# Input chunks requested by TensorE's progress, and an earlier place for two combinations, in an encoder block on eight cores

## The edit

SyncE asks for input chunk k, from the fourth on, only after TensorE has ended its matmuls over chunk k - 3; the weight pieces and tiles behind it in the queue's order wait with it. `chunk_done` counts the chunks whose key and value passes are over. Besides, in the folded steps from the second to the last but one, `folded_output` for "ga second" and "gb second" now stands ahead of the low parts of `A12`, `S2` and `a` of the next step.

```diff
+LEAD = 3
...
+        chunk_done = sem("chunk_done")
...
             def load_input(k):
+                if k >= LEAD:
+
+                    sp.wait_ge(chunk_done, k - LEAD + 1)
                 sp.dma_start(xt[:, k, :], x_t[k]).then_inc(xt_in[k], 16)
...
                 merge_lo(j - 1)
+                folded_output(j, "ga second")
+                folded_output(j, "gb second")
                 operand_lo(j + 1, "A12")
                 operand_lo(j + 1, "S2")
-                folded_output(j, "ga second")
                 operand_lo(j + 1, "a")
-                folded_output(j, "gb second")
                 operand_lo(j + 1, "S4")
                 operand_lo(j + 1, "S3")
...
                         if k == KD - 1:
                             ins.then_inc(tile_done, 1)
+                    if k < KD - LEAD:
+                        ins.then_inc(chunk_done, 1)
```

## The program it belongs to

```python
h = rms_norm(x, norm_g[l])                                  # x: (1, 4096, 1024)
proj = jnp.einsum('bsd,de->bse', h, w_in[l])                # 1024 -> 4352 columns
q, k, v, z_a, u_b, z_b, g_a, g_b = jnp.split(proj, offsets, axis=-1)
attn = windowed_gqa(q, k, v, attn_sink[l]) * jax.nn.silu(z_a)
y_a = jnp.einsum('bsc,cd->bsd', attn, w_branch_a[l])
pool = multiscale_pool(u_b, pool_w[l], pool_scale[l]) * jax.nn.silu(z_b)
y_b = jnp.einsum('bsc,cd->bsd', pool, w_branch_b[l])
merged = jax.nn.sigmoid(g_a) * y_a + jax.nn.sigmoid(g_b) * y_b
x = x + jnp.einsum('bsd,de->bse', merged, w_out[l])
return rms_norm(x, final_norm_g)
```

## Baseline

| | us |
|---|---|
| time, median of 3 runs | 339.06 (338.37 to 339.81) |
| the profiled execution's own time | 340.23 |
| its span on the slowest core (core 0) | 338.1 |
| spans of cores 1 to 7 | 334.2, 334.3, 336.5, 336.0, 334.5, 334.2, 336.2 |
| TensorE busy on core 0 | 326.4 (97%) |
| VectorE busy | 251.0 (74%) |
| ScalarE busy | 190.3 (56%) |
| transfers on SyncE's queue | 36.29 MB |

### One profiled run, no edit

One profiled execution on the slowest core, in us unless ns is written; L12 is line 12 of the kernel. 1 busy time (PEld: TensorE's weight loads), 2 busy tenths in 40 slices (PEclk: granted clock), 3 DMA queues, 4 the chain that ended last, 5 costly groups with the idle time before them and its releaser, 6 DMA issues.

```text
span 338.1 us, 4971 instructions; the slowest of 8 cores (334.2 to 338.1 us)
## 1 busy us (share of the span) xinstructions
PE 326.4 (97%) x1822; PEld 281.6 (83%) x1822; DVE 251.0 (74%) x445; ACT 190.3 (56%) x364; POOL 46.6 (14%) x46
## 2 busy tenths in 40 slices
PE   8799999999999999999999999989999999999992
PEld 4588878889898998988778899979989899888882
DVE  2498279757698989988789988999797866613445
ACT  3698097436687877787497435545545453311222
POOL 2003100000203527157330000000000000000010
PEclk9899999999999999999999999999999999999998
DMA  7956123221101042011793131356070546300113
GB/s 154 306 165 251 62 65 114 72 76 65 46 18 62 11 125 62 15 57 64 250 268 105 63 124 63 120 193 221 30 248 9 181 125 196 115 2 0 56 68 124
DMA packets 13207, 36.79 MB, mean 109 GB/s; under 512 B 1664, under 2 KB 3328, under 8 KB 13184
## 3 DMA queue, kind: packets, MB, share of 16 engines
q1 hardware_dynamic: 12896, 36.29, 33.6%
q10 hardware_dynamic: 288, 0.20, 0.2%
HBM read 34.38 MB, written 2.10 MB: 108 GB/s over the span
## 4 chain that ended last, share of the span: by engine, by line
PE 84%; DVE 6%; issue 3%; DMA 3%; ACT 1%; SPq 1%; POOLq 0%; POOL 0%; ACTq 0%; DVEq 0%
PE bank L1501 18%; PE bank L1503 18%; PE bank L1502 18%; PE bank L1655 5%; PE bank L1658 5%; PE bank L1657 5%; PE bank L1623 3%; PE bank L1534 3%; DMA arena_f<-in_x_t 3%; DVE w_lo L981 2%; PE bank L1608 2%; PE bank L1636 2%; PE bank L1635 2%; PE bank L1610 2%; PE bank L1536 1%
## 5 line engine op out<-in xcount | busy, mean ns | idle before, releaser
L1501 PE MATMUL bank<-h_hi,w_hi 128*128 128x512 f32 (+1 forms) x192 | 69.9, 364 | 0.1
L1502 PE MATMUL bank<-h_lo,w_hi 128*128 128x512 f32 (+1 forms) x192 | 68.8, 358 | 0.0
L1503 PE MATMUL bank<-h_hi,w_lo 128*128 128x512 f32 (+1 forms) x192 | 68.8, 358 | 0.0
L972 DVE TENSOR_TENSOR w_lo<-raw,w_hi 128x1024 fp32r<-128x1024 f32 (+1 forms) x33 | 40.7, 1242 | 21.9 <-ACT w_hi L610 21.9
L1655 PE MATMUL bank<-h_hi,w_hi 128*128 128x256 f32 x144 | 40.6, 282 | 1.4 <-DVE arena_f L1053 1.4
L1501 PEld LDWEIGHTS bank<-h_hi,w_hi 128*128 128x128 f32 x192 | 36.2, 188 | 5.8 <-DVE w_lo L972 0.8
L1503 PEld LDWEIGHTS bank<-h_hi,w_lo 128*128 128x128 f32 x192 | 36.2, 188 | 5.7
L1658 PE MATMUL bank<-h_hi,w_lo 128*128 128x256 f32 x144 | 40.7, 282 | 0.0
L1657 PE MATMUL bank<-h_lo,w_hi 128*128 128x256 f32 x144 | 40.6, 282 | 0.0
L1502 PEld LDWEIGHTS bank<-h_lo,w_hi 128*128 128x128 f32 x192 | 36.2, 189 | 4.7
L610 ACT ACTIVATE w_hi<-raw 128x1024 fp32r<-128x1024 f32 (+1 forms) x33 | 31.2, 959 | 14.6 <-PE bank L1503 14.5
(11 more groups left out here) (176 smaller groups left out, 725.4 us busy)
## 6 DMA issues: line engine op xcount, KB each, us to landing
raw<-in_w_in SPq DMA_DIRECT2D x31, 512.0 KB, 4.3
raw<-in_w_ab SPq DMA_DIRECT2D x8, 512.0 KB, 3.8
raw<-in_w_out SPq DMA_DIRECT2D x8, 512.0 KB, 4.3
arena_f<-in_x_t SPq DMA_DIRECT2D x8, 384.0 KB, 9.5
arena_f<-in_x_t SPq DMA_DIRECT2D x4, 512.0 KB, 5.2
arena_f<-in_x SPq DMA_DIRECT2D x4, 512.0 KB, 5.7
out<-arena_f SPq DMA_DIRECT2D x6, 256.0 KB, 2.0
raw<-in_w_in SPq DMA_DIRECT2D x8, 128.0 KB, 8.0
```

The lines of the kernel that those rows point to most:

```text
L972: nc.vector.tensor_tensor(w_lo[:, tile_slot(t), 0:n], raw[:, w % RAWS, 0:n], w_hi[:, tile_slot(t), 0:n].bitcast(F32), ALU.subtract).then_i ...
L1501: nc.tensor.matmul(dst, a[0], b[0], start=start, stop=False)
L1502: nc.tensor.matmul(dst, a[0], b[1], start=False, stop=False)
L1503: return nc.tensor.matmul(dst, a[1], b[0], start=False, stop=stop)
```

## Timing with the edit

Slower: a run takes 0.7% more time than it did.

The changed kernel took 341.44 us in the median of 11 runs, the kernel before 339.4 us in the median of 11; the ratio is 1.007 (95% interval 1.0051 to 1.0089). It is slower by 0.7%. In some executions of these kernels, that of 375.53 us here among them, cores ran at a mean granted clock near 0.8 or 0.9 and took some 350 us or more; the ratios leave such executions out. The profiled execution took 340.99 us, with spans of 334.5, 337.0, 338.8, 333.3, 338.5, 334.7, 334.8 and 333.6 us on cores 0 to 7: core 2 is now the slowest, and core 0, which was the slowest before, went from 338.1 to 334.5.

What follows compares the result with a forecast made beforehand. TensorE was taken to bound the kernel almost everywhere; 3.8 us at most on core 0, less a remaining gap and the next cores (336.5), gave about 3 us off 339.06: 336.2 us, range 334.4 to 339.2.

Steps and rivals of the forecast that it cites:

- the fourth chunk "just fits": Head: fourth chunk, requested at 9.3 us, wanted near 14 us; 3.3 us plus 0.93 us of ScalarE fits, perhaps leaving a few tenths.
- The slower way that it named: Head: fourth chunk needs 9.5 us, lands near 18.8; TensorE idles about 4 us, clock falls; about 342 us; slower outcomes 0.12.
- The gap in the head that was to be won: Core 0's head: 2.10 us idle for the third chunk plus 1.7 us of lower clock, about 3.8 us in all.
- 3 us of gain: Whole kernel: 3.8 us at most on core 0, less a remaining gap and the next cores (336.5), about 3 us.
- The folded steps: said to be worth nothing: Folded steps: new order gains nothing; TensorE's only wait, 1.4 us at 283.63 us, is in the last step, left unchanged.
- spare time: Folded steps: VectorE has spare time behind the three low parts; no size given.

## Afterwards

### Why the prediction was wrong

A time of 336.2 us was forecast (334.4 to 339.2), faster; the kernel became slower, 341.44 us against 339.4 us. **The main cause is that the paced chunks are requested too late.** With the lead changed from three chunks to five, and nothing else, the kernel took 337.22 us and not 341.44; with the pacing alone, without the new order, it took 342.39 us (ratio to the kernel before 1.0143, 1.0077 to 1.0209). What the late requests cost were waits of 0.4 to 1.2 us for paced chunks on seven of the eight cores and, on three of them, 0.6 to 1.0 us for the sum of squares behind them.

*The step that failed: the fourth chunk "just fits".* The prediction took it that the fourth chunk, requested when TensorE ends the first, comes just in time: it set a landing of 3.3 us plus 0.93 us of ScalarE against 4.7 us between the request and TensorE's need. But 3.3 us is the shortest of eight landings on one core. After the change the median landing was 4.4 to 5.4 us, by core: less than the 7.7 to 9.9 us with all chunks in flight, but not the best case. The other side of the comparison was too large as well: a lead of three chunks is counted from the end of one chunk, so it leaves two chunks of TensorE's work, 4.2 us on core 4, before the requested one is wanted. ScalarE had the chunk only after 4.2 us and needs about 1 us more before TensorE can start, so TensorE waited 1.01 us. The page "SBUF — State Buffer" of the Trainium skill, section "The DMA setup-cost knee", fits a transfer's time as about 2 us plus its bytes at 436 GB/s. An estimate from this page for 384 KB is 2.9 us; the traces show 3.3 us at best before the change, 3.0 us after it, and then 4.4 to 5.4 in the median, and the measurement decides. Weight pieces and the other cores' loads are under way at the same time; how much of the difference they make is not measured.

*What the step left out.* It looked at the fourth chunk only. Each of the five paced chunks has the same race. Before, the eighth was at ScalarE at about 22.2 us on core 4 and its matmuls began at 27.20 us, and the chunks that lay ready also fed the sum of squares. After the change it came at 27.48 us on this core, so that TensorE waited 1.07 us for it and 0.97 us for the sum of squares ten microseconds later. The granted clock of 0.67 and 0.91 (means of four microseconds each from 38 us), which followed on this core, took 1.7 us more.

*The slower way that it named is what happened,* late requests with gaps and, on some cores, a lower clock, though in several waits of 0.4 to 1.2 us and not in one of 4 us. It forecast 342 us for it and gave all slower outcomes 0.12. That 342 lies so near to 341.44 is in part luck: its own terms, a landing at 18.8 us plus 0.93 us of ScalarE against a need near 14 us, give a gap of nearly 6 us and not 4, and it counted no gain from the folded steps.

*The gap in the head that was to be won.* The prediction put 3.8 us of core 0's span down to its wait for the third chunk and the lower clock behind it. That fewer requests in flight bring this chunk earlier was right: on the starved core it came at 11.09 us and not at 13.09, over all cores at 11.27 us at the latest, and core 0's span fell by 3.6 us, the 1.4 us of the folded wait among it. But the same gap also opens at the first chunk, where no pacing acts: core 2 waited 2.10 us for its first chunk after the change (it came at 7.59 us), as core 3 had waited 1.97 us before. Core 2 became the slowest core at 338.8 us because the late requests came on top: three waits for paced chunks, 1.8 us together, and one for the sum of squares. The first and the last of its waits are:

```profile
8.57 0.50 PE L1539 MATMUL bank<-h_hi,w_hi 128*128 128x512 f32 x1 [2.10 <-ACT h_hi L711]
...
39.95 0.27 PE L1585 MATMUL bank<-ones_r,arena_r 128*128 128x8 f32 x1 [0.95 <-DVE arena_r L1167]
```

With a lead of five chunks core 2 waited 1.98 us for its first chunk, none for any other, and ended at 334.3 us. The prediction took the spread between cores as if one cause made it. It also counted 3 us of gain although it knew the next core at 336.5 us: with core 0 at 338.1 us, that left 1.6 us, as core 3's gap was at the first chunk, which the change does not move.

*The folded steps: said to be worth nothing, worth 0.57%.* With the new order alone the kernel took 337.32 us, 0.9943 (0.9925 to 0.9961) times the kernel before. The prediction put TensorE's 1.4 us wait in the last folded step, whose order the change leaves alone, since it took the last of the six times that this combination runs; and it gave VectorE spare time. The wait was in the second step, as the timeline of core 0 before shows:

```profile
222.59 0.41 DVE L1053 TENSOR_TENSOR arena_f<-arena_f,bank 128x256 f32<-128x256 f32 x1
...
223.06 0.39 PE L1655 MATMUL bank<-h_hi,w_hi 128*128 128x256 f32 x1 [1.40 <-DVE arena_f L1053]
```

There VectorE had no idle time from 207.98 to 225 us and was behind TensorE; three low parts, about 0.6 us each from start to start, stood ahead of the combination. After the change the combination ends, at 219.28 us, before TensorE has ended the product ahead of it, and the next product follows with no idle time:

```profile
218.87 0.41 DVE L1058 TENSOR_TENSOR arena_f<-arena_f,bank 128x256 f32<-128x256 f32 x1
...
219.58 0.28 PE L1662 MATMUL bank<-h_hi,w_hi 128*128 128x256 f32 x1
```

The low parts that went behind it were not waited for on any core. So the change is a gain of about 0.6% and a larger loss in one. The two measured apart, 1.0143 x 0.9943 = 1.0085, agree with the whole at 1.007 (1.0051 to 1.0089), but that is no sharp test, as the first factor is known only to within 0.7%.

What stays open is the exact time of a version with all weight pieces requested ahead of the fourth chunk, why the clock fell behind the sum of squares on some cores only, and whether a lead of four is enough; it was not tried. That the weight pieces held up behind the paced chunks are the cause is not borne out: with them requested first, TensorE still waited up to 2.7 us for the fourth chunk and up to 2.0 us for the eighth.

### What to carry to other kernels

A request that waits for the consumer's progress must lead by the landing time under the kernel's own load, read as a median or worse and not as the shortest row, plus every engine between the landing and the consumer; count the lead from the event that releases the request. Here a buffer that is there anyway and fills ahead cost no time that can be measured (337.32 us with all chunks requested at once, 337.22 us with a lead of five), and other engines lived on it. Before a wait is put down to a step of the code, find the row in which the waiting engine stood idle: the last row of the releasing line is not the one that was waited for.

### What the runs showed of the hardware

With all chunks requested at once, a 384 KB transfer took 7.7 to 9.9 us to land in the median of a core; with three in flight 4.4 to 5.4 us, and the shortest landing on core 0 stayed at 3.3 us. The first chunk, requested at 1.15 us on every core, reached ScalarE anywhere between 4.51 and 7.59 us in the two profiled runs, and another core was last each time. The third chunk reached ScalarE at 13.09 us at the latest before the change, at 12.41 us with a lead of five and at 11.27 us with a lead of three, so more requests in flight do delay it. The lateness is shared out within pairs of cores: in both traces with all chunks requested at once, one core of each pair 0 and 1, 2 and 3, 4 and 5, 6 and 7 got its third chunk 1.5 to 3.4 us after the other, and with a lead of three 0.7 to 1.7 us after it. Which core of a pair is late changes from run to run, and whether a core's own later requests or its neighbour's delay the chunk, no run here separates.
